# A gated product with roles turned round: activations as the loaded operand, expert rows streamed in 512 columns, sums left in six PSUM banks

## The chip, the cores and the metric

One Trainium2 chip, one core. The metric is the device time of one execution in microseconds; several executions are timed and the median is given. A profile of one execution shows every engine's instructions.

## What is computed

A decoder trunk of two layers over 544 tokens (512 of a prompt, 32 of a sample group). Each layer has a token mixer and then a channel mixer that retrieves experts by product keys; this study is about the latter:

```python
def peer(h, w_q, sub_k1, sub_k2, emb_u, emb_v):
    '''y = sum_h sum_i g_hi v_e gelu(u_e . x).'''
    ...
        act = jax.nn.gelu(jnp.einsum('nd,nhkd->nhk', xb, emb_u[eb]), approximate=False) * gb
        return jnp.einsum('nhk,nhkd->nd', act, emb_v[eb])
...
    ffn = peer(hf, ...)
    x = layer_norm(ALPHA * x + gate2 * ffn, p['ln_g'][l, 1], p['ln_b'][l, 1])
```

There are 16,384 experts with rows u and v of 1024 features. For the first 384 tokens (three tiles of 128) the kernel computes all experts densely, with gates that are zero for experts a token did not choose. For the fourth tile of 128 tokens and the 32 of the sample group it fetches the chosen rows only.

## The kernel before

The program is a list of stages; all engines run each stage in their own order and meet at its end (`drain`, `stage_over`). The stage in question is `stage_experts`, which runs once per layer. It goes through the experts in 32 turns of 4 slots of 128 experts (`turns`, `TPG`).

In a slot, the product with u (`hidden`, L1688) makes the activations of 128 experts for the 384 tokens in one of two PSUM banks; ScalarE applies the gelu, VectorE multiplies by the gates (`multiply`, L1851). The product with v (`output`, L1692 to L1708) adds the slot's part to the result. All operands are split into a high and a low part in fp32r (ScalarE copies the high part, VectorE subtracts to get the low part), and three products hi x hi, hi x lo, lo x hi are summed. So the names: `hR`, `uR`, `vR`, `aR` (in the trace h_parts_d, u_parts_d, v_parts_d, a_parts_d) hold the two parts of the tokens, of u, of v and of the gated activations; `u_part` (L1842), `v_part` (L1846) and `a_lo` (L1855) make low parts, `hi_part` (L1741 for u, L1743 for v) and `a_hi` (L1753) high parts.

TensorE's order in a turn: `hidden` of slots 0 and 1 of the next turn, `output` of this turn, `hidden` of slots 2 and 3 of the next. So in the trace one stretch of L1688 x96 holds the slots 2, 3 and then 0, 1 of two successive turns, and its last quarter is a slot 1. In `output` a block of 128 features of v is the loaded operand and the activations stream in 384 columns. The result is feature-major: eight blocks of 128 features by 384 tokens. Two blocks stay in PSUM for all turns (`KEPT`, L1704); the other six go through two banks, and VectorE adds each to a sum `Y` in SBUF (`add_y`, L1889). Two more banks hold the sum `acc` of the fetched rows.

For the picked rows GpSimd issues indirect fetches (L1811), five of u and five of v in a turn, each of 128 rows; VectorE takes dot products of the fetched u rows (`dot`, L1863) and adds scaled v rows (`accumulate`, L1880) to `acc` in PSUM (four of five) or to `y_sample` in SBUF (the fifth). These steps stand between the additions of `add_y`. Rows of u and v for the dense part come by SyncE's queue into a ring of 8 slots.

After the stage, `stage_close` turns `Y` back to token-major with TensorE transposes (L253), gates it, adds it to x and normalizes.

Of the kernel before, what the change touches and what calls it, by code (L numbers as in the profile page):

```python
# [13 lines left out]
F32 = mybir.dt.float32  # L14
# [7 lines left out]
P = 128  # L22
# [171 lines left out]
def build(nc, d):  # L194

    ctx = ExitStack()
    with ctx:
# [364 lines left out]
        def stage_close(l, which, w_o=None, yT=None, turner=None):  # L562
            A = Arena(arena_buf, arena_w)
            if yT is not None:
                y_sample = A(D, at=KC * ND)
# [8 lines left out]
            tps = mark("y_tok_ps", NT - 1) if yT is not None else None  # L574
# [17 lines left out]
            def pe(e):  # L592
# [6 lines left out]
                else:  # L599
                    for t, np_ in TILES:  # L600
                        if t == 4:
                            e.wait_ge(*z_ready(2))
                        if t == PICK:
                            continue
                        if t > PICK:
                            for g in range(2):
                                mm = e.matmul(ps[0:np_, 2 * (t % 4) + g, :], K["fold"], y_sample[:, g * 512:(g + 1) * 512], start=True, stop=True)
                        else:
                            for k in range(KC):
                                mm = transpose(e, ps[0:np_, 2 * (t % 4) + k // 4, (k % 4) * P:(k % 4 + 1) * P], yT[:, k, cols(t, np_)])  # L610
                        mm.then_inc(tps.sem, 1)
# [15 lines left out]
            def dve(e):  # L627
# [3 lines left out]
                def residual(t, np_, g):  # L631

                    if w_o is not None:
                        out_rows.wait(e, g, t)
                        b = (5 * g + t) % 8
                    else:
                        e.wait_ge(*tps(t + 1 - (t >= PICK)))
                        b = 2 * (t % 4) + g
                    i = gated[0]
                    gated[0] += 1  # L640
                    c = slice(g * 512, (g + 1) * 512)
                    e.tensor_tensor(z[0:np_, i % 2], ps[0:np_, b, :], gate[0:np_, t // 4, c], ALU.mult).then_inc(z_ready.sem, 1)
# [982 lines left out]
        def stage_experts(l, turner):  # L1625
            A = Arena(arena_buf, pick_exp_w)
            Y = A(KC, ND)
            y_sample = A(D)
            gel = [Y[:, 0], Y[:, 1], A(ND), A(ND)]
# [10 lines left out]
            ACC, KEPT = 6, 2  # L1640
            acc = ps[:, ACC:ACC + 2, :].rearrange("p b n -> p (b n)")
# [4 lines left out]
            h_ps, h_read, a_hi_done, a_done, y_ps, y_read = (mark(*s) for s in (  # L1646
                ("H_ps", n_slots), ("H_read", n_slots + 2), ("A_hi", n_slots), ("A_done", n_slots + 2),
                ("Y_ps", KC * turns + 1), ("Y_read", (KC - KEPT) * turns + 2)))
            u_hi, v_hi, u_lo, v_lo, g_mul = (mark(s, n_slots) for s in ("W_hi", "ket_ps__v_hi", "ket_done__u_lo", "att_ps__v_lo", "G_multiplied"))
            h_split, zeroed, xrow_ps, xrow_done = mark("h_split", 3), mark("Y_zero", 3), mark("oT_done__xrow_ps", 2), mark("o_read__xrow_done", 2)  # L1650
# [29 lines left out]
            def pe(e):  # L1680
# [55 lines left out]
            def act(e):  # L1736
# [14 lines left out]
                def a_hi(t, tt):  # L1751
                    e.wait_ge(*g_mul(t * TPG + (tt + 1)))
                    e.activation(aR[:, 0, tt], gel[tt], ACT.Copy).then_inc(a_hi_done.sem, 1)  # L1753
# [899 lines left out]
```

## Time and profile before

| what | value |
|---|---|
| median of 3 timed runs | 4430.67 us (4430.37 to 4442.31) |
| the profiled execution's own time | 4430.24 us |
| its span, from first to last instruction | 4428.6 us |
| mean granted TensorE clock over the span | 0.924 of 2.4 GHz |
| busy: TensorE / VectorE / ScalarE / GpSimd | 86% / 70% / 31% / 30% |
| memory traffic | 1151 MB, 260 GB/s on average |

A busy share is an average over stages with different limits, so it says little about one stage; the tables of windows and the chain of work that ended last say more. Matmuls are pipelined: the duration of one is longer than the distance to the next, and the distance is what counts in a stream.

### The profile page before, as it was taken

The page shows a single profiled execution, that of the slowest core. Times are in us where ns is not written, and L with a number is a line of the kernel's source. Part 1 is how long each engine was busy: PE and PEld are TensorE (multiplying, and loading weights), DVE is VectorE, ACT ScalarE, POOL GpSimd, SP SyncE. Part 2 cuts the span into 40 slices and gives each one's busy share as a digit, 9 for nine tenths or more (in the row PEclk, how much of TensorE's full clock was granted, in tenths as well). Part 3 has the DMA queues.
Part 4 walks back from the last instruction along what each step waited for, and adds up shares of the span by engine and source line. Part 5 has one row for each costly group of instructions (what it writes and reads, how often), then busy time and mean ns, then how long its engine had stood idle before and what let it go on. Part 6 is the DMA issues. An engine that isn't in the chain of part 4 may idle for free.

```text
span 4428.6 us, 59893 instructions
## 1 busy us (share of the span) xinstructions
PE 3800.0 (86%) x19517; PEld 3103.1 (70%) x19517; DVE 3117.8 (70%) x6652; ACT 1368.9 (31%) x2266; POOL 1341.6 (30%) x1347
## 2 busy tenths in 40 slices
PE   5998769587999999999488857788579999999994
PEld 1634334367999999999346524344569999999993
DVE  1336458886888888888545611578968888888886
ACT  0300023295333333333111100233663333333331
POOL 0000011294333333433200032112853333334332
PEclk8997889798999999999689986899899999999997
DMA  8695955487998888998377686654468888898883
GB/s 303 229 316 163 309 193 198 167 315 284 309 312 301 309 311 301 310 311 276 135 256 230 209 294 212 227 188 171 172 235 287 309 307 306 306 310 306 307 290 127
DMA packets 482503, 1151.34 MB, mean 260 GB/s; under 512 B 45478, under 2 KB 252343, under 8 KB 479008
## 3 DMA queue, kind: packets, MB, share of 16 engines
q1 hardware_dynamic: 275060, 673.39, 44.0%
q0 software_dynamic: 102016, 366.71, 24.2%
q10 hardware_dynamic: 105296, 109.71, 7.4%
q8 instruction: 56, 0.92, 0.1%
q14 instruction: 75, 0.61, 0.0%
HBM read 952.54 MB, written 197.09 MB: 260 GB/s over the span
## 4 chain that ended last, share of the span: by engine, by line
PE 66%; DMA 10%; DVE 8%; ACT 5%; issue 5%; POOL 2%; SPq 2%; POOLq 1%; ACTq 0%; DVEq 0%
PE ps L1688 24%; PE ps L1707 18%; PE ps L1704 6%; PE ps L274 6%; DMA arena<-in_peer_uT 4%; DMA x<-in_peer_uT 2%; PE ps L253 2%; ACT arena L1574 2%; PE ps L2129 1%; POOL arena L1506 1%; DMA ring<-in_ada_w 1%; PE ps L778 1%; PE ps L286 1%; ACT arena L1564 1%; DVE arena L380 1%
## 5 line engine op out<-in xcount | busy, mean ns | idle before, releaser
L1688 PE MATMUL ps<-h_parts_d,u_parts_d 128*128 128x384 f32 x6144 | 1079.1, 335 | 10.5 <-issue 10.5
L1688 PEld LDWEIGHTS ps<-h_parts_d,u_parts_d 128*128 128x128 f32 x6144 | 1069.4, 188 | 11.3 <-issue 11.3
L1707 PE MATMUL ps<-a_parts_d,v_parts_d 128*128 128x384 f32 x4608 | 809.0, 334 | 0.0
L1707 PEld LDWEIGHTS ps<-a_parts_d,v_parts_d 128*128 128x128 f32 x4608 | 799.6, 188 | 0.0
L274 PE MATMUL ps<-ring,hT 128*128 128x512 f32 (+1 forms) x1344 | 602.6, 607 | 21.7 <-DMA ring<-in_gla_wo 11.7
L1743 ACT ACTIVATE v_parts_d<-ring 128x1024 fp32r<-128x1024 f32 x256 | 249.9, 1047 | 940.3 <-PE ps L1707 940.3
L274 PEld LDWEIGHTS ps<-ring,hT 128*128 128x128 f32 (+1 forms) x1344 | 241.8, 183 | 375.9 <-issue 368.1
L1811 POOL DMA_INDIRECT arena<-in_peer_v,arena x256 | 243.0, 949 | 542.6 <-DVE ps L1880 533.9
L1811 POOL DMA_INDIRECT hT<-u_rows,arena x256 | 291.8, 1140 | 369.9 <-DVE hT L1863 324.9
L1842 DVE TENSOR_TENSOR u_parts_d<-ring,u_parts_d 128x1024 fp32r<-128x1024 f32 x256 | 313.0, 1223 | 104.7 <-ACT u_parts_d L1741 104.3
L1811 POOL DMA_INDIRECT x<-in_peer_v,arena x64 | 224.1, 3502 | 430.8 <-DVE arena L1880 413.4
L1741 ACT ACTIVATE u_parts_d<-ring 128x1024 fp32r<-128x1024 f32 x256 | 271.7, 1062 | 223.6 <-PE ps L1688 211.2
L1880 DVE SCALAR_TENSOR_TENSOR ps<-arena,ps 128x1024 f32<-128x1024 f32 x256 | 329.2, 1286 | 15.4 <-DVE arena L1870 11.3
L1889 DVE TENSOR_TENSOR arena<-arena,ps 128x384 f32<-128x384 f32 x384 | 212.6, 554 | 169.8 <-PE ps L1707 169.8
L1863 DVE SCALAR_TENSOR_TENSOR hT<-hT,arena 128x1024 f32<-128x1024 f32 x256 | 311.8, 1218 | 0.0
L253 PE MATMUL ps<-con,arena 128*128 128x128 f32 (+3 forms) x1115 | 169.5, 296 | 159.5 <-DVE arena L1380 47.4
L1846 DVE TENSOR_TENSOR v_parts_d<-ring,v_parts_d 128x1024 fp32r<-128x1024 f32 x256 | 301.2, 1218 | 0.0
L1506 POOL TENSOR_SCALAR arena<-con,arena 128x128 f32<-128x128 f32 x384 | 289.5, 772 | 24.9 <-DVE arena L1522 21.7
L1704 PE MATMUL ps<-a_parts_d,v_parts_d 128*128 128x384 f32 x1536 | 280.4, 337 | 8.2 <-DVE a_parts_d L1855 8.2
L253 PEld LDWEIGHTS ps<-con,arena 128*128 128x128 f32 (+3 forms) x1115 | 137.7, 155 | 204.5 <-issue 100.9
L1704 PEld LDWEIGHTS ps<-a_parts_d,v_parts_d 128*128 128x128 f32 x1536 | 270.8, 190 | 8.8 <-issue 8.8
L1481 PEld LDWEIGHTS ps<-arena 128*128 128x128 f32 x1536 | 185.7, 198 | 106.1 <-issue 60.2
(305 smaller groups left out, 4460.6 us busy)
## 6 DMA issues: line engine op xcount, KB each, us to landing
ring<-in_peer_uT SPq DMA_DIRECT2D x256, 512.0 KB, 6.8
ring<-in_peer_v SPq DMA_DIRECT2D x256, 512.0 KB, 7.2
arena<-in_peer_uT SPq DMA_DIRECT2D x186, 512.0 KB, 5.5
u_rows<-arena SPq DMA_DIRECT2D x440, 128.0 KB, 4.0
ring<-in_ada_w SPq DMA_DIRECT2D x96, 512.0 KB, 7.3
gates_dense<-arena ACTq DMA_DIRECT2D x24, 2048.0 KB, 6.5
x<-gates_dense ACTq DMA_DIRECT2D x64, 768.0 KB, 13.1
u_rows<-arena SPq DMA_DIRECT2D x76, 512.0 KB, 6.3
```

Source lines behind the costliest of these rows:

```text
L253: return pe.transpose(out, in_, ident[0:in_.shape[0], 0:in_.shape[0]])
L274: mm = pe.matmul(ps[row:row + np_, bank, :], src[:, k, cols(t, np_)], self.slots[s][:, kk * 512:(kk + 1) * 512], start=(k == 0), stop=(k = ...
L1506: ins = e.tensor_scalar(oh1[:, q % OHB, k], K["iota"], cur[:, u, 0, c:c + 1], None, ALU.is_equal)
L1688: mm = e.matmul(ps[:, tt % 2, 0:ND], w[:, m], hR[:, v, k], start=(k == 0 and n == 0), stop=(k == KC - 1 and n == 2))
L1704: mm = e.matmul(ps[:, 2 + m, 0:ND], w[:, rows], aR[:, v, tt], start=(begins and whole and t == 0), stop=(ends and whole and t == turns - 1))
L1707: mm = e.matmul(ps[:, 4 + m % 2, 0:ND], w[:, rows], aR[:, v, tt], start=begins, stop=ends)
L1741: e.activation(uR[:, tt % 2, 0], ring_buf[:, n % RING, :], ACT.Copy).then_inc(u_hi.sem, 1)
L1811: e.indirect_dma_start(to, None, rows, bass.IndirectOffsetOnAxis(at[:, s:s + 1].bitcast(U32), 0)).then_inc(here.sem, 16)
L1842: e.tensor_tensor(uR[:, tt % 2, 1], ring_buf[:, (base + tt) % RING, :], uR[:, tt % 2, 0].bitcast(F32), ALU.subtract).then_inc(u_lo.sem, 1)
L1846: e.tensor_tensor(vR[:, tt, 1], ring_buf[:, (base + TPG + tt) % RING, :], vR[:, tt, 0].bitcast(F32), ALU.subtract).then_inc(v_lo.sem, 1)
L1863: e.scalar_tensor_tensor(out=row, in0=row, scalar=1.0, in1=xrow[:, j // TPG], op0=ALU.mult, op1=ALU.mult, accum_out=dots[:, j:j + 1]).then ...
L1880: e.scalar_tensor_tensor(out=o, in0=v_got[j], scalar=coef[:, j:j + 1], in1=o, op0=ALU.mult, op1=ALU.add).then_inc(acc_done.sem, 1)
```

## The change

`output` turns its operands round: a tile of 128 tokens of the activations is the loaded operand, and a half row of v (512 features) streams. The result is token-major: three tiles of 128 tokens by two halves of 512 features, in six PSUM banks that keep their sums over all turns. `Y`, its additions on VectorE and the waits on them go; `acc` moves from PSUM to SBUF; the waits of `output` and of the high parts of v are per slot; `stage_close` reads the six banks directly, without transposes, and `acc` from SBUF.

```diff
+            acc, y_sample = A(D), A(D)
+            gel = A(TPG, ND)
...
                 def output(t):
-                    e.wait_ge(*v_lo(t * TPG + TPG))
-                    e.wait_ge(*a_done(t * TPG + (TPG + 2)))
                     whole = isinstance(t, int)
-                    for m in range(KC):
-                        if m >= KEPT:
-                            e.wait_ge(*y_read(t * (KC - KEPT) + (m - KEPT + 1)))
-                        rows = slice(m * P, (m + 1) * P)
-                        for tt in range(TPG):
-                            hi, lo = vR[:, tt, 0], vR[:, tt, 1]
-                            for n, (w, v) in enumerate(((hi, 0), (hi, 1), (lo, 0))):
-                                begins, ends = tt == 0 and n == 0, tt == TPG - 1 and n == 2
-                                if m < KEPT:
-                                    mm = e.matmul(ps[:, 2 + m, 0:ND], w[:, rows], aR[:, v, tt],
-                                                  start=(begins and whole and t == 0), stop=(ends and whole and t == turns - 1))
-                                else:
-                                    mm = e.matmul(ps[:, 4 + m % 2, 0:ND], w[:, rows], aR[:, v, tt], start=begins, stop=ends)
+                    for tt in range(TPG):
+                        e.wait_ge(*v_lo(t * TPG + (tt + 1)))
+                        e.wait_ge(*a_done(t * TPG + (tt + 3)))
+                        begins, ends = whole and t == 0 and tt == 0, whole and t == turns - 1 and tt == TPG - 1
+                        for i in range(PICK):
+                            for g in range(2):
+                                for n, (a, v) in enumerate(((0, 0), (0, 1), (1, 0))):
+                                    mm = e.matmul(ps[:, 2 + 2 * i + g, :], aR[:, a, tt, cols(i, P)], vR[:, tt, v, g * 512:(g + 1) * 512],
+                                                  start=(begins and n == 0), stop=(ends and n == 2))
                         mm.then_inc(y_ps.sem, 1)
...
-                    e.wait_ge(*y_ps(t * KC + 1))
                     for j in range(TPG, RING):
+                        e.wait_ge(*y_ps(t * TPG + (j - TPG + 1)))
                         hi_part(t, j)
...
-                def add_y(t, first=False):
+                def picked_rows(t, first=False):
                     if not first:
                         coefficients(t - 1)
-                    for m in range(KC):
-                        if m >= KEPT:
-                            e.wait_ge(*y_ps(t * KC + (m + 2)))
-                            e.tensor_tensor(Y[:, m], Y[:, m], ps[:, 4 + m % 2, 0:ND], ALU.add).then_inc(y_read.sem, 1)
-                        if m < TPG:
-                            if not first:
-                                accumulate(t - 1, m)
-                        else:
-                            dot(t, m - TPG)
+                        for j in range(TPG):
+                            accumulate(t - 1, j)
+                    for j in range(TPG):
+                        dot(t, j)
```

TensorE, a turn of the loop before, from the end of `hidden` of slot 1 (ps is PSUM; an ISA or REGISTER_ALU row prepares a wait):

```order
L1688 MATMUL ps<-h_parts_d,u_parts_d 128x384 x24
L1692 ISA
L1693 REGISTER_ALU
L1704 MATMUL ps<-a_parts_d,v_parts_d 128x384 x24
L1697 ISA
L1707 MATMUL ps<-a_parts_d,v_parts_d 128x384 x12
L1697 REGISTER_ALU
L1707 MATMUL ps<-a_parts_d,v_parts_d 128x384 x12
```

The same place after the change:

```order
L1678 MATMUL ps<-h_parts_d,u_parts_d 128x384 x24
L1684 ISA
L1685 REGISTER_ALU
L1690 MATMUL ps<-v_parts_d,a_parts_d 128x512 x18
L1684 REGISTER_ALU
L1685 REGISTER_ALU
L1690 MATMUL ps<-v_parts_d,a_parts_d 128x512 x18
```

The 96 matmuls in eight groups by feature block have become 72 in four groups by slot, and each group waits for its own slot's parts.

VectorE before, at the end of the stage, from the last low part of the activations of turn 31 (hT and x hold fetched rows, arena the sums, dots and coefficients):

```order
L1855 TENSOR_TENSOR a_parts_d<-arena,a_parts_d 128x384
L1870 TENSOR_TENSOR arena<-arena 128x5
L1880 SCALAR_TENSOR_TENSOR ps<-arena,ps 128x1024 x2
L1889 TENSOR_TENSOR arena<-arena,ps 128x384
L1880 SCALAR_TENSOR_TENSOR ps<-arena,ps 128x1024
L1889 TENSOR_TENSOR arena<-arena,ps 128x384
L1880 SCALAR_TENSOR_TENSOR ps<-arena,ps 128x1024
L1889 TENSOR_TENSOR arena<-arena,ps 128x384
L1863 SCALAR_TENSOR_TENSOR hT,arena<-hT,arena 128x1024
L1889 TENSOR_TENSOR arena<-arena,ps 128x384
```

The same place after the change, to the stage's last operation on VectorE:

```order
L1839 TENSOR_TENSOR a_parts_d<-arena,a_parts_d 128x384
L1854 TENSOR_TENSOR arena<-arena 128x5
L1864 SCALAR_TENSOR_TENSOR arena<-arena 128x1024 x4
L1847 SCALAR_TENSOR_TENSOR hT,arena<-hT,arena 128x1024 x4
L1864 SCALAR_TENSOR_TENSOR arena<-x,arena 128x1024
L1847 SCALAR_TENSOR_TENSOR x,arena<-x,arena 128x1024
L1854 TENSOR_TENSOR arena<-arena 128x5
L1864 SCALAR_TENSOR_TENSOR arena<-arena 128x1024 x4
L1864 SCALAR_TENSOR_TENSOR arena<-x,arena 128x1024
```

The operations that read PSUM have left VectorE's list, the accumulations stand in a row and so do the dots; in the turns of the loop the same block of four and four stands between the first and the second half of a turn's other work.

## Rows read from the trace of the kernel before

**Rows 1.** The page: busy shares, and the chain that ended last by engine and line.
```profile
PE 3800.0 (86%) x19517; PEld 3103.1 (70%) x19517; DVE 3117.8 (70%) x6652; ACT 1368.9 (31%) x2266; POOL 1341.6 (30%) x1347
...
PE 66%; DMA 10%; DVE 8%; ACT 5%; issue 5%; POOL 2%; SPq 2%; POOLq 1%; ACTq 0%; DVEq 0%
PE ps L1688 24%; PE ps L1707 18%; PE ps L1704 6%; PE ps L274 6%; DMA arena<-in_peer_uT 4%; DMA x<-in_peer_uT 2%; PE ps L253 2%; ACT arena L1574 2%; PE ps L2129 1%; POOL arena L1506 1%; DMA ring<-in_ada_w 1%; PE ps L778 1%; PE ps L286 1%; ACT arena L1564 1%; DVE arena L380 1%
```

**Rows 2.** Table of windows: 1000 us of turns of layer 0; tail of that stage.
```profile
core 0: us, PE busy (x) PEld busy (x) DVE busy (x) ACT busy (x) POOL busy (x), PEclk, DMA share, GB/s
...
2098.90:2143.00 44.10, 27.57 (x146) 26.96 (x144) 34.30 (x46) 6.83 (x12) 10.08 (x9) 0.81 0.48 167
...
1100.00:2100.00 1000.00, 1000.00 (x5772) 1000.00 (x5771) 854.63 (x1143) 346.27 (x511) 389.55 (x301) 1.00 0.89 304
```

**Rows 3.** Chain in order of time (start, length, link): a turn, and the tail.
```profile
1487.58 12.48 PE ps L1707 x72
1500.06 16.64 PE ps L1688 x96
1520.86 12.48 PE ps L1707 x72
...
2111.54 6.56 PE ps L1704 x24
2125.26 8.30 issue
```

**Rows 4.** Lines in short stretches: durations in ns, first and last start in us.
```profile
L274 PE MATMUL ps<-ring,hT x64: 592/592/697, 199.1 to 226.2; 128*128 128x512 f32 x64
...
L2129 PE MATMUL ps<-arena,ring x24: 392/392/395, 2353.0 to 2358.3; 128*128 128x272 f32 x24
...
L1481 PEld LDWEIGHTS ps<-arena x48: 186/192/192, 893.0 to 898.2; 128*128 128x128 f32 x48
L1481 PE MATMUL ps<-arena x48: 275/275/377, 893.0 to 898.3; 128*128 128x128 f32 x48
...
L1688 PEld LDWEIGHTS ps<-h_parts_d,u_parts_d x13: 330/330/330, 1057.0 to 1060.9; 128*128 128x128 f32 x13
```

**Rows 5.** Groups of instructions of one turn (1500.06 to 1533.34 us): busy us, mean ns.
```profile
L1707 PEld LDWEIGHTS ps<-a_parts_d,v_parts_d 128*128 128x128 f32 x72 | 12.5, 188 | 0.0
...
L1880 DVE SCALAR_TENSOR_TENSOR ps<-arena,ps 128x1024 f32<-128x1024 f32 x4 | 5.1, 1286 | 0.2 <-DVE arena L1870 0.2
...
L1863 DVE SCALAR_TENSOR_TENSOR hT<-hT,arena 128x1024 f32<-128x1024 f32 x4 | 4.9, 1218 | 0.0
...
L1889 DVE TENSOR_TENSOR arena<-arena,ps 128x384 f32<-128x384 f32 x6 | 3.3, 554 | 2.4 <-PE ps L1707 2.4
...
L1880 DVE SCALAR_TENSOR_TENSOR arena<-x,arena 128x1024 f32<-128x1024 f32 x1 | 1.3, 1278 | 0.0
```

**Rows 6.** Timeline of the tail (start, length, engine, operation).
```profile
2098.94 8.48 PE L1688 MATMUL ps<-h_parts_d,u_parts_d 128*128 128x384 f32 x48
...
2111.32 0.16 DVE L1870 TENSOR_TENSOR arena<-arena 128x5 f32<-128x5 f32 x1
...
2135.77 5.48 DVE L1880 SCALAR_TENSOR_TENSOR ps<-arena,ps 128x1024 f32<-128x1024 f32 x4
2141.35 1.28 DVE L1880 SCALAR_TENSOR_TENSOR arena<-x,arena 128x1024 f32<-128x1024 f32 x1
```

**Rows 7.** Timeline of GpSimd's fetches in one turn; their time to landing.
```profile
1502.07 1.68 POOL L1811 DMA_INDIRECT hT<-u_rows,arena  x1 [1.15 <-DVE hT L1863]
1510.68 3.75 POOL L1811 DMA_INDIRECT x<-in_peer_v,arena  x1 [6.94 <-DVE arena L1880]
...
1521.36 0.94 POOL L1811 DMA_INDIRECT arena<-in_peer_v,arena  x1 [5.68 <-DVE ps L1880]
...
arena<-in_peer_v,arena POOLq DMA_INDIRECT x256, 5.6
```

**Rows 8.** Timeline of a turn: the low half of u that comes latest.
```profile
1510.33 1.22 DVE L1842 TENSOR_TENSOR u_parts_d<-ring,u_parts_d 128x1024 fp32r<-128x1024 f32 x1
```

More of the change, by code:

```diff
@@ L559, in stage_modulate, with stage_close @@
             return sp, pe, act, dve, lambda e: None
-        def stage_close(l, which, w_o=None, yT=None, turner=None):
+        def stage_close(l, which, w_o=None, turner=None):
             A = Arena(arena_buf, arena_w)
-            if yT is not None:
-                y_sample = A(D, at=KC * ND)
+            y_picked, y_sample = A(D), A(D)
             gate = A(2, D)
@@ L573, in stage_close @@
                 ("x_standard", NT), ("x_gained", NT)))
-            tps = mark("y_tok_ps", NT - 1) if yT is not None else None
+            folded = mark("y_sample_folded", 1) if w_o is None else None
             out_rows = RowProduct(2, reserve(8)) if w_o is not None else None
@@ L599, in pe @@
                 else:
[L600 to L607, printed above, removed]
-                        else:
-                            for k in range(KC):
-                                mm = transpose(e, ps[0:np_, 2 * (t % 4) + k // 4, (k % 4) * P:(k % 4 + 1) * P], yT[:, k, cols(t, np_)])
-                        mm.then_inc(tps.sem, 1)
+                    for g in range(2):
+                        mm = e.matmul(ps[0:NS_TOK, g, :], K["fold"], y_sample[:, g * 512:(g + 1) * 512], start=True, stop=True)
+                    mm.then_inc(folded.sem, 1)
             def act(e):
@@ L1645, in stage_experts @@
             g_in = [mark(f"G_stored{v}", 16 * turns // 2) for v in range(2)]
-            h_ps, h_read, a_hi_done, a_done, y_ps, y_read = (mark(*s) for s in (
-                ("H_ps", n_slots), ("H_read", n_slots + 2), ("A_hi", n_slots), ("A_done", n_slots + 2),
-                ("Y_ps", KC * turns + 1), ("Y_read", (KC - KEPT) * turns + 2)))
+            h_ps, h_read, a_hi_done, a_done, y_ps = (mark(*s) for s in (
+                ("H_ps", n_slots), ("H_read", n_slots + 2), ("A_hi", n_slots), ("A_done", n_slots + 2), ("Y_ps", n_slots + TPG)))
             u_hi, v_hi, u_lo, v_lo, g_mul = (mark(s, n_slots) for s in ("W_hi", "ket_ps__v_hi", "ket_done__u_lo", "att_ps__v_lo", "G_multiplied"))
-            h_split, zeroed, xrow_ps, xrow_done = mark("h_split", 3), mark("Y_zero", 3), mark("oT_done__xrow_ps", 2), mark("o_read__xrow_done", 2)
+            h_split, zeroed, xrow_ps, xrow_done = mark("h_split", 3), mark("Y_zero", 2), mark("oT_done__xrow_ps", 2), mark("o_read__xrow_done", 2)
             dot_done, coef_ready, acc_done, gelu_done = (mark(*s) for s in (
@@ L1748, in gelu @@
                         e.wait_ge(*a_done(t * TPG + (tt - 1)))
-                    e.activation(gel[tt], ps[:, tt % 2, 0:ND], ACT.Gelu).then_inc(h_read.sem, 1)
+                    e.activation(gel[:, tt], ps[:, tt % 2, 0:ND], ACT.Gelu).then_inc(h_read.sem, 1)
                 def a_hi(t, tt):
                     e.wait_ge(*g_mul(t * TPG + (tt + 1)))
-                    e.activation(aR[:, 0, tt], gel[tt], ACT.Copy).then_inc(a_hi_done.sem, 1)
+                    e.activation(aR[:, 0, tt], gel[:, tt], ACT.Copy).then_inc(a_hi_done.sem, 1)
                 def gates(t, v):
@@ L1940, in dve @@
                 first_half(1, 0, 1)
-                add_y(0, first=True)
+                picked_rows(0, first=True)
                 second_half(1, 1)
@@ L1945, in dve @@
                         first_half(i * 2 + (u + 1), i + 1, (u + 1) % 2)
-                        add_y(i * 2 + u)
+                        picked_rows(i * 2 + u)
                         second_half(i * 2 + (u + 1), (u + 1) % 2)
                 first_half(turns - 2, turns // 2 - 1, 0)
-                add_y(turns - 3)
+                picked_rows(turns - 3)
                 second_half(turns - 2, 0)
                 first_half(turns - 1, turns // 2 - 1, 1)
-                add_y(turns - 2)
+                picked_rows(turns - 2)
                 second_half(turns - 1, 1, last=True)
-                add_y(turns - 1)
+                picked_rows(turns - 1)
                 accumulate(turns - 2, TPG)
                 dot(turns - 1, TPG)
-                for m in range(KEPT):
-                    e.tensor_copy(Y[:, m], ps[:, 2 + m, 0:ND])
                 coefficients(turns - 1)
```

33 lines of the change are left out of this document (15 added, 18 removed).

## Prediction

> **What bounds the kernel now.** I read the page first: the busy shares, and the chain that ended last [rows 1]. TensorE heads the chain with 66%, and three lines of one stage carry 48% of the span: L1688 (the product with u), L1704 and L1707 (the product with v). These are the 2 x 32 turns of the expert stage. So the next view is the table of windows [rows 2]: in 1000 us of those turns TensorE is busy for all 1000 at the full granted clock (1.00, the 2.4 GHz level), VectorE for 855, ScalarE for 346, GpSimd for 390, and the DMA engines for 89% of the time. Then the chain in order of time [rows 3]: it alternates between L1707 x72 in 12.48 us and L1688 x96 in 16.64 us, with nothing of another engine in between. The 24 matmuls of L1704 fill the 4.16 us left between 1516.70 and 1520.86. A turn is therefore 192 matmuls in 33.28 us, 173.3 ns each, whichever of the two products it is, and TensorE waits for nobody inside it.
>
> The end of the stage is another matter. In the last turn L1704 x24 takes 6.56 us instead of 4.16, because TensorE had idled some 4 us and the granted clock fell (mean 0.81 over the window of the tail), and after the matmuls the chain leaves TensorE: 8.30 us of "issue" and a wait at the stage's end [rows 2, 3]. There VectorE is the engine that finishes last [rows 6].
>
> **The product with v.** Before, a turn has 8 (blocks of 128 features) x 4 (slots) x 3 = 96 matmuls of 384 columns; now it has 4 x 3 (token tiles) x 2 (halves) x 3 = 72 of 512. The columns are the same, 36,864 a turn. What can change is what a matmul costs beyond its columns. At 2.4 GHz 384 columns are 160.0 ns, so 13.3 ns of the 173.3 are extra. Does this extra come once per matmul, or with the columns? No matmul of this kind (fp32r operands) with another width is in the trace, so I bound it.
>
> - Lower bound: only the columns and the extra that other matmuls show. The fp32 matmuls, which stream every column twice, start 430 ns apart at 512 columns (27.1 us over 63) and 230 ns apart at 272 (5.3 us over 23) [rows 4]. The difference is 0.83 ns for a column, two passes at 2.4 GHz, and it leaves about 3 ns per matmul at either width. 512 columns of one pass would be 213.3 + 3 = 216 ns.
> - Upper bound: the extra grows with the columns: 173.3 x 512/384 = 231.1 ns.
> - Middle: 13.3 ns per matmul, whatever its width: 213.3 + 13.3 = 226.7 ns.
>
> I take the middle. The only pair of rows that shows how an extra behaves with width shows it fixed. And at the low granted clock (1.2 GHz) the loads of these fp32r matmuls start 3.9 us/12 = 0.32 us apart [rows 4], which is 384/1.2 with no extra at all; a stream that lost a share of its columns would lose it there too, if the share belonged to the array. A weight load that needs 173 ns by itself would give the lower bound (the load would have been the limit at 384 columns, and no longer at 512). Against that, transposes of 128 columns, with weight loads of the same 128x128 shape and even the longer record (192 ns against 188), start 113 ns apart [rows 4, 5], so a load as such can pass faster than 173 ns.
>
> The Trainium skill, "TensorE: Matmul & The Clock Gate", section "Back-to-back issue gap", gives columns/2.4 + 2.5 ns for a warm matmul. By it 384 columns would take 162.5 ns, where the row has 173.3, so it does not hold for this kind at this width; at 512 columns it would give 215.8 ns, the second rival below.
>
> With the middle value a turn's product takes 72 x 226.7 = 16.32 us for 16.64: 0.32 us less. 31 products per layer lie in the dense part (the last one lies in the tail): 9.9 us per layer.
>
> **What goes from VectorE, and does the cover hold?** The six additions L1889 of a turn go (6 x 554 ns = 3.3 us), and with them their waits on TensorE and TensorE's waits on them. The four accumulations of L1880 write SBUF instead of PSUM: 1278 ns (the row that does this already) instead of 1286 [rows 5]. All of this lies under TensorE, which does not wait for it, so in the dense part it is worth nothing directly; it lowers VectorE from 28.4 to about 25 us in a turn of 33.0. The new waits of a product are per slot and come sooner than the old ones for all four. ScalarE's first halves of v now wait for one slot of the previous product each, instead of for its end, and come up to three quarters of a product, 12 us, earlier, but ScalarE's next order is tied to the products with u as before. The tightest cover is the low half of u for the second product of a turn (L1842): it ends at 1511.55 [rows 8], while TensorE reaches that product at 1512.54 (three quarters into the 16.64 us from 1500.06), 1.0 us later. The operations ahead of it in that half are the same ones, so I leave this slack as it is. If it went, every microsecond late would be paid 62 times.
>
> **The tail of a layer.** Before, TensorE ends the product of turn 30 at 2098.9 and the last two products with u about 8.4 us later, at E = 2107.4. The last product then waits for the last low half of a (until 2111.4), falls to the low clock, and VectorE walks behind it, since its additions and picked rows are interleaved: its last operation ends at 2141.35 + 1.28 = 2142.6 = E + 35.2 [rows 6]. After the change the first slots need only their own parts, so TensorE starts at E, keeps its clock and ends at E + 16.3, and VectorE needs nothing from it. VectorE's own list from the coefficients (they start at 2111.32 = E + 3.9, last 0.16): four accumulations at 1.40 us (5.48 us for four, less one, over three), E + 9.7; four dots at 1.22 less the overlap, 4.6, E + 14.3; one accumulation and one dot, 2.4, E + 16.7; activation and coefficients about 0.7 (before it is 1.2 with two copies in it that go), E + 17.4; four accumulations 5.6 and one 1.3, E + 24.3. That is 10.9 us earlier. The last rows are fetched by GpSimd and land 5.6 us after their issue [rows 7]; if their issue waits for VectorE (below), the last two accumulations may come up to 2 us late. I take 10 us per layer, 9 to 11.
>
> The closing stage loses 24 transposes, which lie under the wait for its first rows from memory; I count nothing for them. The zeroing of the old sum at the stage's start goes too; the first output product starts without a wait there already, so nothing.
>
> **Sum.** The profiled execution took 4430.2 us (span 4428.6), as good as the median of 4430.67. 4430.2 - 2 x (9.9 + 10) = 4390.4, so 4390 us, 0.9% less. A change under 0.3% (13 us) could not be told from none.
>
> **The rivals.**
>
> 1. *The extra was not per matmul but in the columns* (231.1 ns): a product stays at 16.64 us, only the tails remain: 4430 - 20 = 4410. For it: a stream of 4-byte columns at 2.4 GHz asks more per ns than the two-pass fp32 one, and only the full clock shows the extra. Against it: the fp32 pair of widths. 0.18.
> 2. *512 columns hide the extra* (216 ns): 72 x 216 = 15.55 us, 1.1 us less per turn, 34 per layer: 4430 - 2 x (34 + 10) = 4342. For it: no extra at 1.2 GHz, where the columns take 320 ns. Against it: loads do pass every 113 ns elsewhere. 0.22.
> 3. *Slower: the fetches of picked rows starve.* A fetch on GpSimd takes 0.94 us while VectorE reads PSUM or pauses, but 1.68 when it starts inside L1846, and 3.75 when it starts before a run of four VectorE operations that have both inputs in SBUF [rows 7]: it ends 0.8 us after that run. The change takes PSUM out of VectorE's picked rows altogether and sets four accumulations and four dots in one run. If each of the ten fetches of a turn took 3.75 us, a turn would be 37.5 us: 4.2 us more than 33.28, 62 times, less the tails: 4430 + 262 - 20 = 4672. It decides from a mean of 3.3 us per fetch. Against it: an accumulation waits for the one before (0.12 us of pause each), and VectorE will idle some 5 us or more a turn, so that ten fetches find room; and a row has most of a turn until it is used. 0.04. The Trainium skill, "SBUF — State Buffer", section "SBUF: two separate sides", states this lock between GpSimd and a VectorE operation with two SBUF inputs; the 3.75 us agree with it, while the 1.68 us inside a run of L1846 show that the lock can pass between two operations.
> 4. *Nothing*: columns decide, and the tail's end is set by late rows: 4430. 0.04.
>
> **How the numbers follow.** My forecast has 0.52, rivals 0.18, 0.22, 0.04, 0.04. The forecast's own range, by the tails, is 4386 to 4396. Without either of the first two rivals more than 2 in 10 would be left out at the edges once the uncertainty of their tails counts, so the range reaches from 4338 to 4414. All of the forecast and the first two rivals lie more than 13 us below 4430: faster 0.91, the same 0.05, slower 0.04.
>
> **What would show it.** In the changed kernel's chain a product with v should read as x72 in 16.3 us (226.7 ns from start to start); 231 or 216 decides for rival 1 or 2. TensorE should stay at 1.00 and without waits through the turns, and the last product should start right behind the products with u. VectorE's last accumulation should end about 24 us after them. Longer fetches with VectorE waiting for their rows, or waits of TensorE on L1842's successor, would make the prediction wrong.

## The result, and the profile after

The changed kernel takes 4389.15 us (median of 4 runs, 4386.65 to 4397.29) where the kernel before, run beside it, takes 4430.52: a ratio of 0.9905, 95% interval 0.9883 to 0.9928. A second comparison, of five more runs, gave 4391.88 us and 0.9914 (0.9899 to 0.9929). Forecast was 4390, faster.

Below, E is the end of a layer's last product with u, as in the prediction, and "the close" is the first matmul of the closing stage behind it.

The page of the changed kernel answers to [rows 1]: TensorE and VectorE are busy for less, GpSimd for 211 us more.

```profile
PE 3772.6 (86%) x17933; PEld 2893.0 (66%) x17933; DVE 2912.3 (66%) x6262; ACT 1390.6 (32%) x2266; POOL 1552.6 (35%) x1347
```

The table of windows answers to [rows 2]; its columns are the same (us; busy time of TensorE, its loads, VectorE, ScalarE, GpSimd; granted clock; DMA share; GB/s). The rows are 960 us of turns of layer 0, and the end of that stage:

```profile
1100.00:2060.00 960.00, 960.00 (x4886) 877.46 (x4886) 736.29 (x931) 344.31 (x495) 472.80 (x290) 1.00 0.89 309
...
2085.00:2130.00 45.00, 24.20 (x102) 18.11 (x100) 23.20 (x29) 3.51 (x7) 9.63 (x7) 0.80 0.76 269
```

TensorE is still busy for all of the turns, at the full clock of 1.00. VectorE fell from 85% to 77% of them. So the turns are bound as before, and what counts there is the length of the matmuls. The timeline of TensorE in one turn (start, length, operation) answers to [rows 3]:

```profile
1503.08 16.52 PE L1690 MATMUL ps<-v_parts_d,a_parts_d 128*128 128x512 f32 x72
1519.44 16.83 PE L1678 MATMUL ps<-h_parts_d,u_parts_d 128*128 128x384 f32 x96
1536.10 16.52 PE L1690 MATMUL ps<-v_parts_d,a_parts_d 128*128 128x512 f32 x72
```

From start to start the product with v takes 16.36 us and the product with u 16.66, a turn 33.02 us where it was 33.28.

The timeline of the tail of layer 0 (E is 2089.4) answers to [rows 6]; a bracket names the idle time ahead of an instruction and what ended it:

```profile
2089.24 16.52 PE L1690 MATMUL ps<-v_parts_d,a_parts_d 128*128 128x512 f32 x72
...
2093.55 5.46 DVE L1864 SCALAR_TENSOR_TENSOR arena<-arena 128x1024 f32<-128x1024 f32 x4
...
2103.51 1.28 DVE L1864 SCALAR_TENSOR_TENSOR arena<-x,arena 128x1024 f32<-128x1024 f32 x1
2105.06 1.68 POOL L1795 DMA_INDIRECT x<-in_peer_v,arena  x1 [2.96 <-DVE arena L1864]
...
2106.47 5.46 DVE L1864 SCALAR_TENSOR_TENSOR arena<-arena 128x1024 f32<-128x1024 f32 x4
2112.04 1.28 DVE L1864 SCALAR_TENSOR_TENSOR arena<-x,arena 128x1024 f32<-128x1024 f32 x1
...
2115.99 2.77 PE L600 MATMUL ps<-arena,con 128*32 128x512 f32 x3 [10.24 <-POOLq L2525]
```

The last product starts at E with no gap, and VectorE's last accumulation ends at 2113.3, E+23.9. But the close does not begin there. It begins at 2115.99, E+26.6, and its bracket names GpSimd's queue at L2525, the drain with which every engine ends a stage. The same line, asked for by itself in that stretch (count, then shortest, middle and longest duration in ns), shows how long the drains are:

```profile
L2525 POOLq DRAIN  x1: 11107/11107/11107, 2104.8 to 2104.8; - x1
...
L2525 DVEq DRAIN  x1: 1199/1199/1199, 2112.2 to 2112.2; - x1
```

GpSimd's drain lies behind its last fetch of a picked row and ends 9.20 us after the end of that fetch (2105.06 + 1.68 + 9.20 = 2115.94). The trace of before has the same, and the prediction did not look for it: VectorE's last accumulation ended at E+35.2 [rows 6], yet the first matmul of the close (a transpose there) stood at E+37.3, again behind GpSimd. In the chain of [rows 3] the row right behind the 8.30 us of "issue" is that drain:

```profile
2125.26 8.30 issue
2133.57 11.12 POOLq L2550
```

And the timeline there, with the accumulation of VectorE's that GpSimd's last fetch waited for:

```profile
2132.24 1.28 DVE L1880 SCALAR_TENSOR_TENSOR arena<-x,arena 128x1024 f32<-128x1024 f32 x1
...
2133.79 1.68 POOL L1811 DMA_INDIRECT x<-in_peer_v,arena  x1 [8.53 <-DVE arena L1880]
...
2144.72 5.38 PE L253 MATMUL ps<-con,arena 128*128 128x128 f32 x24 [14.14 <-POOLq L2550]
```

### The profile page after: what moved, and what is told of

Its sections match the earlier page's. It is cut to its first block and busy times, and to the rows that moved or that the text cites. A ratio compares the mean times of both kernels' runs of the same rounds, so it can differ in the third digit from the quotient of the medians.

```text
span 4385.0 us, 56247 instructions
## 1 busy us (share of the span) xinstructions
PE 3772.6 (86%) x17933; PEld 2893.0 (66%) x17933; DVE 2912.3 (66%) x6262; ACT 1390.6 (32%) x2266; POOL 1552.6 (35%) x1347
## 5 line engine op out<-in xcount | busy, mean ns | idle before, releaser
L1690 PE MATMUL ps<-v_parts_d,a_parts_d 128*128 128x512 f32 x4608 | 1057.5, 390 | 0.0
L1690 PEld LDWEIGHTS ps<-v_parts_d,a_parts_d 128*128 128x128 f32 x4608 | 864.1, 188 | 177.1
L274 PE MATMUL ps<-ring,hT 128*128 128x512 f32 (+1 forms) x1344 | 601.7, 606 | 22.6 <-DMA ring<-in_gla_wo 12.4
L1795 POOL DMA_INDIRECT arena<-in_peer_v,arena x256 | 374.9, 1464 | 409.8 <-DVE arena L1864 351.3
L1727 ACT ACTIVATE v_parts_d<-ring 128x1024 fp32r<-128x1024 f32 x256 | 271.2, 1062 | 725.5 <-PE ps L1690 725.5
L1795 POOL DMA_INDIRECT hT<-u_rows,arena x256 | 372.4, 1455 | 158.8 <-issue 97.9
L1864 DVE SCALAR_TENSOR_TENSOR arena<-arena 128x1024 f32<-128x1024 f32 x256 | 328.9, 1285 | 20.7 <-DVE arena L1854 11.3
L1500 POOL TENSOR_SCALAR arena<-con,arena 128x128 f32<-128x128 f32 x384 | 290.3, 774 | 23.4 <-DVE arena L1516 21.3
L1847 DVE SCALAR_TENSOR_TENSOR hT<-hT,arena 128x1024 f32<-128x1024 f32 x256 | 298.2, 1221 | 0.0
L1475 PE MATMUL ps<-arena 128*128 128x128 f32 x1536 | 203.0, 287 | 62.9 <-ACT arena L1558 21.6
L380 DVE STREAM_TRANSPOSE arena<-arena 128x1024 f32<-128x1024 f32 x110 | 135.8, 1240 | 115.4 <-DMA arena<-in_peer_uT 107.2
L1151 POOL TENSOR_TENSOR arena<-arena 128x256 f32<-128x256 f32 x68 | 49.5, 728 | 453.8 <-DVE arena L1315 453.8
```

The costliest lines, as they stand in the source:

```text
L274: mm = pe.matmul(ps[row:row + np_, bank, :], src[:, k, cols(t, np_)], self.slots[s][:, kk * 512:(kk + 1) * 512], start=(k == 0), stop=(k = ...
L1475: mm = e.matmul(ps[:, bank_of(u, q), k * NK:(k + 1) * NK], oh1[:, q % OHB, k], oh2[:, q % OHB, k], start=True, stop=True)
L1500: ins = e.tensor_scalar(oh1[:, q % OHB, k], K["iota"], cur[:, u, 0, c:c + 1], None, ALU.is_equal)
L1690: mm = e.matmul(ps[:, 2 + 2 * i + g, :], aR[:, a, tt, cols(i, P)], vR[:, tt, v, g * 512:(g + 1) * 512], start=(begins and n == 0), stop=(e ...
L1795: e.indirect_dma_start(to, None, rows, bass.IndirectOffsetOnAxis(at[:, s:s + 1].bitcast(U32), 0)).then_inc(here.sem, 16)
L1847: e.scalar_tensor_tensor(out=row, in0=row, scalar=1.0, in1=xrow[:, j // TPG], op0=ALU.mult, op1=ALU.mult, accum_out=dots[:, j:j + 1]).then ...
```

## The experiments

The theory: in the turns only the shorter product counts (13.3 ns per matmul, whatever its width), and VectorE's lighter work is hidden; in the tail, VectorE's list ends the stage. The rivals: the additions and banks matter in the turns too; TensorE, or the finer waits, set the tail. The table holds what the traces show of each kernel, for layer 0 and 1. Columns: from a layer's first product with u to E; from E to the end of the last product with v, to the end of VectorE's last accumulation, and to the close; then the median, and the ratio to the kernel before on the same chip with its 95% interval.

| kernel | first u to E | last product | last accumulation | close | median us | ratio |
|---|---|---|---|---|---|---|
| before | 1050.9, 1049.9 | +23.2, +22.6 | +35.2, +34.6 | +37.3, +36.7 | 4430.52 | 1 |
| changed | 1042.5, 1043.5 | +16.4 | +23.9 | +26.6 | 4389.15 | 0.9905 (0.9883 to 0.9928) |
| e1_two_banks | 1052.4, 1052.9 | +24.2, +24.5 | +37.0, +37.3 | +39.6, +39.9 | 4438.54 | 1.0016 (1.0005 to 1.0026) |
| e9_two_banks_again | 1042.7, 1043.5 | +23.4, +23.9 | +35.4, +35.9 | +38.1, +38.5 | 4422.78 | 0.9966 (0.9954 to 0.9979) |
| e2_coarse | 1042.7, 1043.2 | +23.2, +23.5 | +23.9 | +26.6 | 4392.65 | 0.9916 (0.9903 to 0.9928) |
| e3_adds | 1042.9, 1043.3 | +16.4 | +27.4, +27.8 | +30.1 | 4400.91 | 0.9930 (0.9917 to 0.9944) |
| e4_short | 1043.0, 1043.3 | +16.4 | +21.2, +21.3 | +26.6 | 4393.18 | 0.9912 (0.9897 to 0.9926) |
| e5_w256 | 1070.1, 1070.8 | +17.3 | +23.9 | +26.6 | 4449.76 | 1.0041 (1.0029 to 1.0053) |
| e6_load64 | 1048.7, 1049.4 | +16.6 | +23.9 | +26.6 | 4408.68 | 0.9952 (0.9936 to 0.9968) |
| e7_early | 1049.5, 1049.0 | +16.4 | +11.0 | +16.5 | 4386.16 | 0.9893 (0.9877 to 0.9910) |
| e8_early2 | 1042.7, 1043.2 | +16.4 | +11.0 | +16.5 | 4377.53 | 0.9867 (0.9852 to 0.9882) |
| e10_order | 1042.5, 1043.1 | +16.4 | +24.1 | +24.2 | 4395.56 | 0.9901 (0.9886 to 0.9916) |
| e11_changed_again | 1042.7, 1043.4 | +16.4 | +23.9 | +26.6 | 4391.88 | 0.9914 (0.9899 to 0.9929) |
| e12_early2_again | 1042.6, 1042.2 | +16.4 | +11.0 | +16.5 | 4374.72 | 0.9879 (0.9863 to 0.9895) |

The stages ahead of the first product with u, whose instructions are the same in all of these, took between 1046.9 and 1057.4 us. The medians carry such differences; the four columns of the stage don't, so they decide where a few us matter. The table stands for one profiled execution of each kernel.

### The product alone: e1_two_banks, e9_two_banks_again

```diff
@@ output(t)
-for tt in range(TPG):
-    ... six banks, banks 2 to 7
+for b in range(6):
+    i, g = divmod(b, 2)
+    if b >= 2:
+        e.wait_ge(*y_read(t * 4 + (b - 1)))
+    for tt in range(TPG): ... bank 2 + b if b < 2 else 4 + b % 2
@@ picked_rows(t), VectorE
+for b in range(6):
+    if b >= 2:
+        e.tensor_tensor(Y[:, b - 2], Y[:, b - 2], ps[:, 4 + b % 2, :], ALU.add)
+    for j in ((0,), (1,), (2,), (3, 4), (5,), (6, 7))[b]: ...   # j < 4 accumulate, else dot
```

> Only the product with v is turned round here. Two of its six blocks of sums stay in PSUM, the other four go through two banks and are added by VectorE into SBUF as before (4 additions of 128x512 a turn for 6 of 128x384), the scaled sums are in PSUM again, and all waits stand as in the kernel before. Theory (in the dense part only the shorter product counts, and the rest of the gain is in the two tails): the dense part gives its 20 us for 62 turns, the tail stays as it was, so about 4410 us. Rival (the gain comes from the additions taken away and the six banks, not from the product's shape): about 4430 us.

Neither came: 1.0016. The product with v has its 16.36 us here as well, but the gain is gone from the turn. The timeline of one turn shows where (TensorE, its loads, VectorE):

```profile
1565.21 17.17 PE L1679 MATMUL ps<-h_parts_d,u_parts_d 128*128 128x384 f32 x96
1565.41 0.69 DVE L1878 TENSOR_TENSOR arena<-arena,ps 128x512 f32<-128x512 f32 x1 [0.68 <-PE ps L1695]
1566.02 1.22 DVE L1852 SCALAR_TENSOR_TENSOR hT<-hT,arena 128x1024 f32<-128x1024 f32 x1
...
1567.16 1.22 DVE L1852 SCALAR_TENSOR_TENSOR hT<-hT,arena 128x1024 f32<-128x1024 f32 x1
...
1576.59 1.22 DVE L1831 TENSOR_TENSOR u_parts_d<-ring,u_parts_d 128x1024 fp32r<-128x1024 f32 x1
1577.93 4.14 PEld L1679 LDWEIGHTS ps<-h_parts_d,u_parts_d 128*128 128x128 f32 x24 [0.37 <-issue]
```

VectorE can make its last addition only when TensorE has ended the product (1565.41). Two dots stand behind it, then the splits of v and u. The low half of u ends at 1577.81; TensorE would reach that slot at 1565.21 + 12.50 = 1577.71. It comes too late, and TensorE stops: the product with u takes 17.01 us from start to start for 16.66, a turn 33.36. This is the cover that the prediction named as the tightest ([rows 8], 1.0 us), lost in this kernel and paid 62 times. The kernel before had one dot behind its last addition, so the next kernel has that too:

```diff
-    for j in ((0,), (1,), (2,), (3, 4), (5,), (6, 7))[b]:
+    for j in ((0,), (1,), (2,), (3, 4), (5, 6), (7,))[b]:
```

> As e1_two_banks, but one dot stands behind VectorE's last addition of a turn for two, as in the kernel before. Theory (the 0.32 us that TensorE waited in each turn of e1_two_banks came from the second dot behind that addition, 1.14 us that delay the low half of u): the wait is gone, a layer's first product with u to E takes 1043 us for 1052.6, the tail stays: about 4419 us. Rival (additions of 512 columns, tied to the product's end, cost it by themselves): 4438 us.

The theory held. The timeline of TensorE has turns of 33.03 us again:

```profile
1575.06 16.52 PE L1695 MATMUL ps<-v_parts_d,a_parts_d 128*128 128x512 f32 x72
1591.42 16.83 PE L1679 MATMUL ps<-h_parts_d,u_parts_d 128*128 128x384 f32 x96
1608.09 16.52 PE L1695 MATMUL ps<-v_parts_d,a_parts_d 128*128 128x512 f32 x72
```

The ratio is 0.9966 (0.9954 to 0.9979), 15 us of 4430: the product's part, 7.3 us per layer in the first column. The tail stayed (E+38.1 to the close).

### What gives the tail: e2_coarse, e3_adds

```diff
@@ e2_coarse: output(t); ScalarE's halves of v alike
+e.wait_ge(*v_lo(t * TPG + TPG))
+e.wait_ge(*a_done(t * TPG + (TPG + 2)))
 for tt in range(TPG):
-    e.wait_ge(*v_lo(t * TPG + (tt + 1)))
-    e.wait_ge(*a_done(t * TPG + (tt + 3)))
```

> The changed kernel, but with the waits for the output and for v's high halves taken for all four slots of a turn at once, as before the change. Theory (VectorE's list ends the tail, TensorE has some 7 us of slack there, and the dense part has no waits on TensorE): 4389 us, at most 2 to 3 us more. Rival (the waits slot by slot brought the tail's gain): about 6 us per layer come back, 4401 us.

As the theory has it. TensorE starts the last product 4.1 us late and ends it at E+23.2, and the close begins at E+26.6 all the same. The timeline of TensorE there:

```profile
2099.79 19.10 PE L1690 MATMUL ps<-v_parts_d,a_parts_d 128*128 128x512 f32 x72 [4.12 <-DVE a_parts_d L1839]
2122.26 3.56 PE L600 MATMUL ps<-arena,con 128*32 128x512 f32 x4 [3.37 <-POOLq L2525]
```

So the waits slot by slot, and with them the clean start of the last product, are worth nothing in the changed kernel. With additions on VectorE that wait for this product, as before the change, a late start may count; e2 doesn't test that.

```diff
@@ e3_adds: picked_rows(t)
+for j in range(6):
+    if not (first and j == 0):
+        e.wait_ge(*added(t * 6 + j))
+    e.tensor_tensor(spare[:, 2], spare[:, 0], spare[:, 1], ALU.add).then_inc(added.sem, 1)
 for j in range(TPG):
     dot(t, j)
```

> The changed kernel, with six additions of 128x384 in SBUF put back on VectorE in each turn, on spare tiles that nobody reads (about 0.6 us each, 3.6 us a turn). Theory (VectorE's work is hidden under TensorE in the dense part and ends the stage in the tail): nothing in the dense part, +3.6 us per layer in the tail, about 4396 us. Rival (VectorE's relief matters in the dense part too): up to 3.6 us in each of 62 turns, up to 4610 us.

From first product with u to E nothing changed (1042.9 and 1043.3), the close moved from E+26.6 to E+30.1, with GpSimd's last fetch and its drain again ahead of it:

```profile
2119.38 1.68 POOL L1797 DMA_INDIRECT x<-in_peer_v,arena  x1 [7.48 <-DVE arena L1866]
...
2130.31 3.62 PE L600 MATMUL ps<-arena,con 128*32 128x512 f32 x4 [13.72 <-POOLq L2532]
```

VectorE's work is hidden in the turns and counts in the tail: 3.5 us per layer for the 3.6 forecast. The median, 4400.91, is 5 us over the forecast 4396; the stages ahead of the first product with u took 1057.4 us in this kernel's profiled execution.

### What ends the stage: e4_short, e10_order

```diff
@@ e4_short: the last turn's accumulations
-accumulate(turns - 1, j)
+accumulate(turns - 1, j, 32)     # 32 of 1024 columns
```

> The changed kernel, with the last five accumulations of a layer over 32 of their 1024 columns (it leaves out the rest of the last turn's scaled rows). Theory (VectorE's list ends the tail): about 5.6 us less per layer, 4378 us. Rival (TensorE's last product ends it): 4389 us.

Here the theory fell, and the rival with it. VectorE ends 2.7 us earlier (not 5.6: it now waits for the last fetched row), TensorE has been done for 10 us, and the close still begins at E+26.6. The brackets of the tail tell why:

```profile
2112.34 1.68 POOL L1795 DMA_INDIRECT x<-in_peer_v,arena  x1 [2.95 <-DVE arena L1864]
...
2117.66 0.25 DVE L1864 SCALAR_TENSOR_TENSOR arena<-x,arena 128x32 f32<-128x32 f32 x1 [2.58 <-DMA x<-in_peer_v,arena]
...
2123.27 3.62 PE L600 MATMUL ps<-arena,con 128*32 128x512 f32 x4 [10.24 <-POOLq L2525]
```

The fetch ends at 2114.02, GpSimd's drain 9.20 us later, the close follows. The fetch waits for an accumulation of VectorE's that frees its buffer, so an early entry of VectorE's list decides, not its end. The next kernel moves that entry:

```diff
@@ e10_order: VectorE, behind the last turn's second half
-picked_rows(turns - 1)
-accumulate(turns - 2, TPG)
-dot(turns - 1, TPG)
+coefficients(turns - 2)
+for j in range(ROWS):
+    accumulate(turns - 2, j)
+for j in range(ROWS):
+    dot(turns - 1, j)
```

> The changed kernel, with the last accumulation of the last turn but one moved ahead of the last turn's four dots, in the tail alone. Theory (the stage ends with GpSimd's drain, which ends some 10.9 us after the start of its last fetch, and that fetch waits for this accumulation): the last fetch starts at about E+13.0 for E+15.7, GpSimd's drain ends at E+24 and VectorE's at E+25.1, so the close begins at E+25.2 for E+26.6, 1.4 us less per layer, 4386 us. Rival (the length of VectorE's list ends the stage, which stays as it is): E+26.6, 4389 us.

```profile
2111.95 1.97 POOL L1795 DMA_INDIRECT x<-in_peer_v,arena  x1 [0.30 <-issue]
...
2122.66 1.28 DVE L1864 SCALAR_TENSOR_TENSOR arena<-x,arena 128x1024 f32<-128x1024 f32 x1
2124.05 2.77 PE L600 MATMUL ps<-arena,con 128*32 128x512 f32 x3 [7.86 <-DVEq L2527]
```

The fetch starts at E+12.1 for E+15.7, GpSimd's drain ends at 2111.95 + 1.97 + 9.20 = 2123.12, E+23.3. Now VectorE's own drain names the close (the bracket says DVEq), at E+24.2: 2.4 us less with a list of the same length, where the theory had 1.4 (its fetch at E+13.0, its list's end at E+25.1). GpSimd's drain is shown as the end of the changed kernel's stage. The two layers' 5 us are too little for the medians (0.9901 for 0.9905).

### What the 13.3 ns belong to: e5_w256, e6_load64

```diff
@@ e5_w256: output(t)
-for g in range(2): ... vR[:, tt, v, g * 512:(g + 1) * 512]
+for q in range(4): ... vR[:, tt, v, q * 256:(q + 1) * 256]
@@ e6_load64: output(t), behind the first slot
-... ps[:, 2 + 2 * i + g, :], aR[:, a, tt, cols(i, P)] ...
+... ps[0:P // 2, 2 + 2 * i + g, :], aR[:, a, tt, cols(i, P // 2)] ...
```

> The changed kernel, with the product with v in streams of 256 columns (144 matmuls a turn for 72, the same 36,864 columns). Theory (each matmul costs a fixed 13.3 ns beside its columns): 120.0 ns each, 17.28 us a turn, +0.96 us in each of 62 turns, about 4449 us. Rival 1 (the extra is in proportion to the columns): 115.6 ns, 4389 us. Rival 2 (the weight load and the matmul do not overlap far enough, 173 ns each): 24.96 us a turn, about 4925 us.

The timeline of TensorE: the product with v takes 17.26 us from start to start, 119.9 ns for each of 144.

```profile
1519.77 17.43 PE L1690 MATMUL ps<-v_parts_d,a_parts_d 128*128 128x256 f32 x144
1537.03 16.81 PE L1678 MATMUL ps<-h_parts_d,u_parts_d 128*128 128x384 f32 x96
```

256, 384 and 512 columns give 120, 173.3 and 226.6 ns: 13.3 ns each time beside the columns at 2.4 GHz. The median 4449.76 is the 4449 of the theory. It also rules out that a load of 128 columns needs 173 ns by itself.

> The changed kernel, with 64 instead of 128 columns loaded for each matmul of the product with v after the first slot (it leaves out half of the tokens of each tile in that product). Theory A (the 13.3 ns belong to the matmul, whatever is loaded): 226.7 ns, 4389 us. Theory B (they belong to the loaded columns): about 220.0 ns, -0.48 us in each of 62 turns, about 4359 us.

```profile
1512.84 16.72 PE L1691 MATMUL ps<-v_parts_d,a_parts_d 128*64 128x512 f32 x72
1529.40 16.82 PE L1678 MATMUL ps<-h_parts_d,u_parts_d 128*128 128x384 f32 x96
```

Both missed: 16.56 us a product, 230.0 ns a matmul, more than with the full load. The starts no longer stand 226.6 ns apart each time, but repeat 224, 227, 234, 230, 236, 229. Theory B's 220.0 ns is out. Each matmul here also writes 64 rows of PSUM for 128, so the 3.4 ns can't be put down to the load alone, and their cause stays open.

### A version that is faster than both: e7_early, e8_early2

Part of VectorE's list behind E, with GpSimd's last fetch in it, can be moved ahead of E. The dots of turn t move from turn t+1 into turn t, and the accumulations with them, so that behind E only one set of coefficients and five accumulations are left:

```diff
@@ e7_early: VectorE
 first_half(0, 0, 0)
-second_half(0, 0, rows=False)
-first_half(1, 0, 1)
 picked_rows(0, first=True)
+second_half(0, 0)
+first_half(1, 0, 1)
+picked_rows(1)
 second_half(1, 1)
...
-picked_rows(turns - 1)
-accumulate(turns - 2, TPG)
-dot(turns - 1, TPG)
 coefficients(turns - 1)
@@ ScalarE, in turn(t)
-if not first:
-    picked_gelu(t - 1)
+picked_gelu(t)
```

> The changed kernel, with the work on the picked rows one turn earlier, so that after a layer's last product with u only one set of coefficients and five accumulations are left on VectorE. Theory (VectorE's list, which ended 7.5 us after TensorE's last product, now ends some 5 us ahead of it): 7.3 us less per layer, about 4375 us. Rival (what is asked for earlier comes too late: the rows of a turn, or the low half that TensorE waits for): 4389 us or more.

The close begins at E+16.5, right behind TensorE's last product: 10.1 us earlier, where 7.3 were expected, since GpSimd's last fetch has moved ahead too. But the first column is 6 us longer, and the timeline of TensorE at the layer's start shows its gap:

```profile
1052.66 19.04 PE L1678 MATMUL ps<-h_parts_d,u_parts_d 128*128 128x384 f32 x96 [5.26 <-issue]
1075.42 11.21 PE L1678 MATMUL ps<-h_parts_d,u_parts_d 128*128 128x384 f32 x48 [3.73 <-issue]
```

VectorE's four dots of the first turn stand ahead of the split of u for the second turn, which is not hidden there. Behind the gap the granted clock is 0.50 (the 1.2 GHz level) from 1075.4 to 1080.0, so the 48 matmuls take 11.21 us, where 48 at 173.3 ns are 8.3: together with the gap that is 6.6 of the 7.0 us in this layer. The next kernel puts them behind it:

```diff
@@ e8_early2: VectorE; ScalarE's gelu of turn 0 behind a_hi(0, 3)
 first_half(0, 0, 0)
-picked_rows(0, first=True)
 second_half(0, 0)
+picked_rows(0, first=True)
+dot(0, TPG)
```

> As e7_early, but the five dots of a layer's first turn stand behind that turn's splits of u and v and not ahead of them, on VectorE, and their gelu behind the turn's last high half on ScalarE. Theory (the first turn's dots held TensorE for some 6 us per layer in e7_early, and nothing else was lost): from a layer's first product with u to E (the end of its last product with u) 1043 us as in the changed kernel, the close begins at E+16.5 for E+26.6, 10 us less per layer: about 4370 us. Rival (the moved dots hold the low halves of u for the second turn in their place): at least 3 us of it per layer come back, 4376 us or more.

```profile
1048.47 27.23 PE L1678 MATMUL ps<-h_parts_d,u_parts_d 128*128 128x384 f32 x144 [5.26 <-issue]
1075.54 10.63 PE L1690 MATMUL ps<-v_parts_d,a_parts_d 128*128 128x512 f32 x46
```

The gap is gone, the first column is back at 1043, the close at E+16.5. The median is 4377.53, above the rival's 4376, but on this chip the kernel before takes 4436.61; the ratio is 0.9867, and by it 4430.5 becomes 4371.6 us. The first column decides against the rival. A run of both kernels on one chip compares them directly:

> The changed kernel once more, beside the next run on one chip. Theory: 0.9905 of the kernel before, E+26.6 to the close in both layers. Rival (its first comparison was a lucky draw of the stages ahead of the first product with u, which were 10 us shorter in its profiled execution): 0.992 or more.

> The kernel of e8_early2 once more, beside e11_changed_again. Theory: 10 us less per layer than the changed kernel, all of it between E and the close: 20 us, 0.0045 of the time, less than e11_changed_again. Rival (part of it comes back in the stages behind, which are not the same from run to run): less than half of that.

4391.88 and 4374.72: 17.2 us less, near the 20 of the theory and more than the rival's half. The changed kernel's own rival is not settled by its ratio: 0.9914 lies between the theory's 0.9905 and the rival's 0.992, and its interval (0.9899 to 0.9929) holds both. The profiled executions bear the rival's reason out: with 1057.0 us ahead of the first product with u, the changed kernel took 4394.05, 36.2 us less than the kernel before (4430.24, with 1056.6 us there), while its first one, with 1046.9, took 43.6 less. E+26.6 came again in both layers.

## Why the prediction was right, step by step

- **The product with v**: 226.7 ns were forecast; the starts stand 226.6 ns apart, and w256 shows the law at a third width. Rivals 1 (231.1 ns) and 2 (216 ns) are out. The Trainium skill, "TensorE: Matmul & The Clock Gate", section "Back-to-back issue gap", gives 2.5 ns on top of the columns as the gap of an isolated warm matmul; the rows of this stream of fp32r matmuls show 13.3 at all three widths, and they decide.
- **9.9 us per layer in the turns**: mis-sized; it is 7.9. The first column fell by 8.4 and 6.4. From a layer's 25th matmul to E it fell by 7.9 in both (1044.3 to 1036.5). The first 24, behind a wait of 5.26 us, took 6.5 and 5.6 us before (mean granted clock 0.62 and 0.74) and 6.0 and 7.1 after (0.68 and 0.57), which the prediction did not count. A turn gained 0.26 us, not 0.32: the first nine matmuls of a product with v stand 224 to 236 ns apart, and the first six of a product with u 171 to 186, before the spacing settles. That is 0.04 us and 0.03 us a turn. Before, with 384 columns in both products, every start was 173 ns behind the last.
- **The additions are hidden in the turns**: right for their work (e3_adds), with one condition that the prediction left out. Their tie to the product's end must not push the low half of u past its 1.0 us of cover. e1_two_banks crossed it by one dot, and the whole gain of the product was gone. In the changed kernel the tie is gone, but the cover has not grown: from the end of the low half to the start of its product it is mostly 0.85 us before and after, and in e3 too (0.83 in the prediction's own turn, which it read as 1.0). VectorE idles some 5.4 us a turn until ScalarE's high half of u for the slot just ahead is there, and its list from there to this split takes the 4.9 us that it took before, so the time that VectorE gained doesn't lengthen this cover. The waits of VectorE in the 960 us (in all, times, longest):

```profile
DVE u_parts_d L1826 <- ACT u_parts_d L1725: 194.9, 88, 5.4
```

- **The tail, 10 us per layer**: the size was right (E+37.3 and +36.7 became +26.6, so 10.7 and 10.1), VectorE's end too (E+23.9 for E+24.3), but the step "VectorE is the engine that finishes last" was wrong, before the change as after it. GpSimd's drain ended 2 us behind VectorE before and 2.6 us behind it after. That the size came out is in part luck: the last fetch waits for an accumulation in VectorE's list, and as that list moved up by 11 us, so did the fetch (E+26.4 to E+15.7) and the drain behind it. The part of the change that did it is the additions taken out of the tail, with their waits on the product. Before, the six waits there take 7.8 us and the additions 3.3; this is the longest wait:

```profile
2120.22 0.55 DVE L1889 TENSOR_TENSOR arena<-arena,ps 128x384 f32<-128x384 f32 x1 [5.96 <-PE ps L1707]
```

  In e9, which keeps four of them, the waits take 8.9 us and the additions 2.7; e3, with additions that wait for no product, lost only 3.5. How much of the waits came from the product's late start, and how much from its length, no run separates.
- **Rival 3, the fetches**: the longer fetches are there. In the changed kernel the fetches of v's rows and of u's take longer on GpSimd. These are its groups in the turns (busy us, mean ns), after and then before:

```profile
L1795 POOL DMA_INDIRECT arena<-in_peer_v,arena x116 | 171.0, 1474 | 193.4 <-DVE arena L1864 167.2 <-issue 26.2
L1795 POOL DMA_INDIRECT hT<-u_rows,arena x116 | 169.3, 1459 | 35.4 <-issue 35.4
```

```profile
L1811 POOL DMA_INDIRECT hT<-u_rows,arena x114 | 131.1, 1150 | 125.5 <-DVE hT L1863 124.3 <-issue 1.2
L1811 POOL DMA_INDIRECT arena<-in_peer_v,arena x116 | 109.7, 945 | 251.6 <-DVE ps L1880 248.4 <-issue 3.1
```

  But the ten fetches of a turn take 16 us of 33, a mean of 1.6 us, far from the 3.3 at which it would decide, and no engine waits for their rows. The Trainium skill, "SBUF — State Buffer", section "SBUF: two separate sides", states a lock that would explain it; the longer fetches agree in kind, but no run isolates it. Moving the sums into SBUF is at most part of it: in e9, with the sums in PSUM, the same groups take 1121 ns (v's rows) and 1428 (u's).
- **The sum**: 2 x (7.4 + 10.4) = 36 us of the stage for the 40 forecast, with the 7.4 that the first column fell by on average. The profiled execution fell by 43.6, since the stages ahead of the first product with u, which the change doesn't touch, took 1046.9 us in it for 1056.6. In the second execution of the changed kernel they took 1057.0. The medians of the two comparisons are 41 and 40 us apart. Why they are some 4 us more than the stage's own 36 is not settled; the spread of single runs is larger. So a median within 1 us of the 4390 is luck as well: the stage itself gave 4 us less than forecast.

## What to carry to other kernels

Where a matmul costs a fixed time beside its columns, wider streams at the same number of columns are worth that time per matmul saved, but only while the engine that splits the operands keeps its cover. Read what ends a stage from the bracket of the first instruction behind it, not from the engine whose last row stands latest: here a drain behind a fetch, which no busy time shows, closed the stage. And work that trails a loop can be moved a turn ahead, as here, where the first turn alone had to keep its old order.

## What the runs showed of the hardware

- GpSimd's drain at the end of this stage ended 9.20 to 9.22 us after the end of its last indirect fetch, in both layers of every kernel here, whether that fetch took 0.94, 1.68 or 1.97 us. What it waits for that long isn't shown.
- fp32r matmuls at the 2.4 GHz level cost 13.3 ns beside their columns at 256, 384 and 512 columns; with 64 loaded columns for 128, and 64 rows written, it was 3.4 ns more at 512 columns, not less.
- Where 384-column matmuls follow 512-column ones or the other way round, the spacing took six to nine matmuls to settle, 0.03 to 0.04 us each time. The cause stays open.
